# Half contractions around both stage changes, weights four groups ahead in the branch stage, a fourth gate place

### What is the reference?

```python
h = rmsnorm(x, norm_w[l])
proj = jnp.einsum('bsd,de->bse', h, w_in[l])
u_p, z_p, u_c, b_c, c_c, z_c, g_logit = jnp.split(proj, SPLIT_POINTS, axis=-1)
y_pool = causal_multiscale_pool(u_p, pool_w[l], pool_scale[l]) * jax.nn.silu(z_p)
y_conv = causal_gated_shortconv(u_c, b_c, c_c, conv_w[l], conv_b[l]) * jax.nn.silu(z_c)
ys = jnp.stack([y_pool, y_conv], axis=2)
br = jnp.einsum('bsnc,ncd->bsnd', ys, w_branch[l])
gates = jax.nn.sigmoid(g_logit.reshape(b, s, N_BRANCHES, d) + gate_b[l])
merged = jnp.sum(gates * br, axis=2)
x = x + jnp.einsum('bsd,de->bse', merged, w_out[l])
return rmsnorm(x, final_norm_w)
```

### Which lines change?

The last three gate groups (29, 30, 31) are cut along the contraction: first the lower halves of all three ("gl", 8 k-steps, result left in the gate's area), then the upper halves ("gh"), whose result VectorE adds before the sigmoid. The lower activations of the branch stage are fetched as the last "gl" group's products end, the upper ones as the last "gh" group's do. The first four branch groups are two of the lower branch and two of the upper. The first three output groups are cut in the same manner into "wl" and "wh"; "wl" waits for lower merged tiles alone. A half group's weights take half a place each, so that the two sets of four raw blocks hold four half groups or branch groups. Gate 31 lies in another area, and gates come back into four places, the fourth made of unused parts of the weights' area; a gate is fetched after the merge that frees the place four before it. The stores of gates 29 and 30 come after the fetch of the lower tiles in SyncE's queue.

```diff
@@ -49,14 +49,32 @@
     GROUPS += [("up", 2 * _G), ("up", 2 * _G + 1), ("zp", 2 * _G), ("zp", 2 * _G + 1), ("gt", _G)]
     for _p in (2 * _G, 2 * _G + 1):
         GROUPS += [("uc", _p), ("cc", _p), ("bc", _p), ("zc", _p)]
-GROUPS += [("gt", _n) for _n in range(4, 32)]
+
+
+GROUPS += [("gt", _n) for _n in range(4, 29)] + [("gl", _n) for _n in (29, 30, 31)] + [("gh", _n) for _n in (29, 30, 31)]
 NA = len(GROUPS)
 GATES = [(_n % 2, _n // 2) for _n in range(32)]
-BRANCHES = [(_n % 2, _n // 2) for _n in range(28)] + [(0, 14), (0, 15), (1, 14), (1, 15)]
+BRANCHES = ([(0, 0), (0, 1), (1, 0), (1, 1)] + [(_n % 2, _n // 2) for _n in range(4, 28)]
+            + [(0, 14), (0, 15), (1, 14), (1, 15)])
 GROUPS += [("br", _n) for _n in range(32)]
 NB = len(GROUPS)
-GROUPS += [("wo", _n) for _n in range(16)]
+GROUPS += [("wl", _n) for _n in range(3)] + [("wh", _n) for _n in range(3)] + [("wo", _n) for _n in range(3, 16)]
 NG = len(GROUPS)
+HALF_KINDS = ("gl", "gh", "br", "wl", "wh")
+
+
+PLACE, TURN, BEFORE = [], [], []
+_next, _last, _turns = 0, [None] * 4, [0] * 4
+for _g, (_k, _i) in enumerate(GROUPS):
+    _size = 1 if _k in HALF_KINDS else 2
+    assert _next % _size == 0
+    PLACE.append(_next)
+    _turns[_next] += 1
+    TURN.append(_turns[_next])
+    BEFORE.append(max((_last[_q] for _q in range(_next, _next + _size) if _last[_q] is not None), default=None))
+    for _q in range(_next, _next + _size):
+        _last[_q] = _g
+    _next = (_next + _size) % 4
 HALO_KINDS = ("up", "uc", "cc")
 
 HALOS_BEFORE = [0]
...
@@ -183,14 +201,14 @@
             return STG[:, t * TH:(t + 1) * TH]
 
         def raw(g, which, cols):
-            s = 4 * (g % 2) + RAW[which]
-            return WR[:, s * WSLOT:s * WSLOT + cols]
+            at = (4 * (PLACE[g] // 2) + RAW[which]) * WSLOT + PLACE[g] % 2 * 1024
+            return WR[:, at:at + cols]
 
         def shared(i, cols):
             return WR[:, (8 + i) * WSLOT:(8 + i) * WSLOT + cols]
 
         def wcols(g):
-            return 1024 if NA <= g < NB else 2048
+            return 1024 if GROUPS[g][0] in HALF_KINDS else 2048
 
         def weights(g, m):
             n = wcols(g)
@@ -216,16 +234,28 @@
 
             return area[:, ch * TU:(ch + 1) * TU]
 
-        GATE_BUF = [PLf, WA, WB]
-
         def gate_area(n):
-            return PLf if n < 4 else WA if n % 2 == 0 else WB
+            return PLf if n < 4 or n == 31 else WA if n % 2 == 0 else WB
 
         def gate_store(n):
 
-            return (0, n) if n < 4 else (1 + n % 2, (n - 4) // 2)
-
-        XR = [PLf, WA, WB]
+            return (0, n) if n < 4 else (0, 4) if n == 31 else (1 + n % 2, (n - 4) // 2)
+
+
+
+        SHARED3 = WR[:, 8 * WSLOT:11 * WSLOT].rearrange("q (i c) -> q i c", i=3)[:, :, 1024:2048].bitcast(F32)
+        PIECES = [WR[:, (8 + i) * WSLOT + 1024:(9 + i) * WSLOT].bitcast(F32) for i in range(3)] + [PWf[:, 512:1024]]
+        GATE_BUF = [None, WB, WA, PLf]
+
+        def gate_quadrant(n, th, ch):
+            if n % 4 == 0:
+                return PIECES[2 * ch + th]
+            return quadrant(GATE_BUF[n % 4], th, ch)
+
+        def gate_loaded(n):
+            return (32 if n % 4 == 0 else 16) * (n // 4 + 1)
+
+        XR = [WA, WB, PLf]
 
         def dest(g, th, ch):
 
...
@@ -258,20 +288,21 @@
                     t.wait_ge(pool_y, 4 * (n + 1))
 
             def activations(g, m):
-                if g < NA:
-                    if g == 0:
-                        t.wait_ge(h_sums, 16 * 5)
-                        t.wait_ge(h_copied, 16 * 2)
-                elif g < NB:
-                    t.wait_ge((ys_lo if BRANCHES[g - NA][0] == 0 else ys_hi)[m], 16)
-                elif g == NB:
-                    t.wait_ge(mg_lo[m], 16)
-                    t.wait_ge(mg_hi[m], 16)
+                kind, n = GROUPS[g]
+                if g == 0:
+                    t.wait_ge(h_sums, 16 * 5)
+                    t.wait_ge(h_copied, 16 * 2)
+                elif kind == "br":
+                    t.wait_ge((lo_in if BRANCHES[n][0] == 0 else hi_in)[m], 16)
+                elif kind == "wl":
+                    t.wait_ge(lo_in[m], 32)
+                elif kind == "wh":
+                    t.wait_ge(hi_in[m], 32)
 
             def operand(g, m, k):
-                if NA <= g < NB:
-                    return tile(8 * BRANCHES[g - NA][0] + k, m)
-                return tile(k, m)
+                kind, n = GROUPS[g]
+                upper = kind in ("gh", "wh") or kind == "br" and BRANCHES[n][0] == 1
+                return tile(8 * upper + k, m)
 
             def product(g, m, name, fresh, halo=None):
                 K = wcols(g) // 128
@@ -280,7 +311,7 @@
                 activations(g, m)
                 ins = None
                 for k in range(K):
-                    if g == NB and k == K - 1 and m == M3:
+                    if GROUPS[g][0] == "wh" and k == K - 1 and m == M3:
                         t.wait_ge(m_tiles, 16)
                     if halo is not None:
                         which, ch, first, made = halo
...
@@ -405,12 +436,18 @@
                 if g < 2:
                     a.wait_ge(rs_made, 3)
                     a.wait_ge(h_raw, 32)
-                elif g < NA + 2:
+                    return
+                kind, n = GROUPS[g - 2]
+                if kind == "gh":
+                    a.wait_ge(gh_made, 4 * (n - 28))
+                elif kind == "br":
+                    a.wait_ge(g_mul, 4 * (n + 1))
+                elif kind == "wl":
+                    a.wait_ge(xl_made, 4 * (n + 1))
+                elif kind in ("wh", "wo"):
+                    a.wait_ge(xn_made, 4 * (n + 1))
+                else:
                     a.wait_ge(c22_made, g - 1)
-                elif g < NB + 2:
-                    a.wait_ge(g_mul, 4 * (g - 2 - NA + 1))
-                else:
-                    a.wait_ge(xn_made, 4 * (g - 2 - NB + 1))
 
             def functions(g):
 
...
@@ -544,17 +586,25 @@
                     v.wait_ge(y_tap0, 2 * (n + 1))
                 elif kind == "zc":
                     v.wait_ge(y_gated, 2 * (n + 1))
-                elif kind == "gt":
+                elif kind in ("gt", "gl"):
                     buf, before = gate_store(n)
                     if before:
                         v.wait_ge(gate_out[buf], 16 * before)
                     elif n >= 4:
                         v.wait_ge(conv_y, 32)
-                elif kind == "br" and n >= 1:
+                elif kind == "gh" and n > 29:
+                    v.wait_ge(gh_made, 4 * (n - 29))
+                elif kind == "br" and n == 0:
+                    v.wait_ge(gh_made, 12)
+                elif kind == "br":
                     v.wait_ge(g_mul, 4 * n)
-                elif kind == "wo" and n == 0:
+                elif kind == "wl" and n == 0:
                     v.wait_ge(g_mul, 4 * 32)
-                elif kind == "wo":
+                elif kind == "wl":
+                    v.wait_ge(xl_made, 4 * n)
+                elif kind == "wh" and n == 0:
+                    v.wait_ge(xl_made, 12)
+                elif kind in ("wh", "wo"):
                     v.wait_ge(xn_made, 4 * n)
 
             def c12(g):
@@ -682,18 +732,24 @@
                 v.wait_ge(conv_y, 4 * (n + 1))
                 tiles_of(stg, conv_tiles)
 
-            def br_gate(g, n):
-                br, m = BRANCHES[n]
-                G = GATE_BUF[n % 3]
-                v.wait_ge(gate_in[n % 3], 16 * (n // 3 + 1))
+            def gate_add(g, n):
                 v.wait_ge(c22_made, g + 1)
                 for th in range(2):
                     for ch in range(2):
-                        q = quadrant(G, th, ch)
+                        q = quadrant(gate_area(n), th, ch)
+                        add(q, q, dest(g, th, ch)).then_inc(gh_made, 1)
+
+            def br_gate(g, n):
+                br, m = BRANCHES[n]
+                v.wait_ge(gate_in[n % 4], gate_loaded(n))
+                v.wait_ge(c22_made, g + 1)
+                for th in range(2):
+                    for ch in range(2):
+                        q = gate_quadrant(n, th, ch)
                         mul(q, q, dest(g, th, ch)).then_inc(g_mul, 1)
                 if br == 0:
                     return
-                G0 = GATE_BUF[BRANCHES.index((0, m)) % 3]
+                n0 = BRANCHES.index((0, m))
                 dst = stg
                 if m == 15:
                     v.wait_ge(pe_prod, NT * NB)
...
@@ -886,31 +944,47 @@
                     s.wait_ge(pool_tiles if kind == "zp" else conv_tiles, n + 1)
                     s.dma_start(out=ys_d[:, :, c * TH:(c + 1) * TH].rearrange("t q c -> q t c"),
                                 in_=STG3).then_inc(ys_out, 16)
-                elif kind == "gt" and n < 31:
+                elif kind == "gt":
                     gate_away(n)
+
+            def residual(n):
+                s.dma_start(out=XR[n % 3][:, 0:4 * TH], in_=x_d[n]).then_inc(xr_in[n % 3], 16)
 
```

(118 more changed lines are left out.)

3 lines of the change are left out of this document (2 added, 1 removed).

### What did one profiled run look like?

The page is one execution under the profiler, slowest core; times in us unless marked ns, Lnnn a source line. Parts: engine busy times, 40 slices in busy tenths (PEclk is TensorE's granted clock), DMA queues, the critical chain, the costliest instruction groups (busy, mean ns, idle before and its releaser), DMA issues.

```text
span 3171.1 us, 38573 instructions; the slowest of 8 cores (3145.8 to 3171.1 us)
## 1 busy us (share of the span) xinstructions
PE 2796.0 (88%) x13934; PEld 1281.3 (40%) x14218; DVE 1758.2 (55%) x2363; ACT 458.5 (14%) x688; POOL 272.5 (9%) x520
## 2 busy tenths in 40 slices
PE   0099999999999999999999999996898984999990
PEld 0044444444444444444444444442343431444440
DVE  5954555455565457455443343432688885455656
ACT  4201011111111110111111111111111110111110
POOL 0000000000000000000000000000111110000000
PEclk9599999999999999999999999998999997999995
DMA  8236555655656664654765666558898989877849
GB/s 243 33 67 116 87 98 99 103 94 92 106 91 111 98 104 86 109 95 80 145 128 126 135 132 131 133 126 224 193 196 172 202 166 234 219 182 162 173 132 343
DMA packets 151287, 441.47 MB, mean 139 GB/s; under 512 B 11584, under 2 KB 67264, under 8 KB 133440
## 3 DMA queue, kind: packets, MB, share of 16 engines
q0 software_dynamic: 74304, 237.01, 46.7%
q1 hardware_dynamic: 76800, 201.98, 19.2%
HBM read 583.52 MB, written 92.41 MB: 213 GB/s over the span
## 4 chain that ended last, share of the span: by engine, by line
PE 82%; DMA 6%; DVE 5%; SPq 4%; issue 2%; ACT 0%; DVEq 0%; ACTq 0%; POOLq 0%
PE ps L293 80%; DMA WR<-wbr 3%; SPq L927 2%; DMA BIG<-x 1%; DVE PL L803 1%; SPq L873 1%; SPq L910 1%; PE ps L354 1%; DVE BIG L488 1%; PE ps L288 1%; DVE BIG L856 1%; DMA mg_hold<-STG 1%; SPq L906 1%; DMA BIG<-ys_hold 1%; DVE BIG L491 0%
## 5 line engine op out<-in xcount | busy, mean ns | idle before, releaser
L293 PE MATMUL ps<-BIG,WR 128*128 128x512 bf16 x12264 | 2759.8, 381 | 131.3 <-DMA BIG<-mg_hold 48.0
L293 PEld LDWEIGHTS ps<-BIG,WR 128*128 128x128 bf16 x12544 | 1225.1, 98 | 1626.8 <-issue 168.9
L488 DVE TENSOR_TENSOR WR<-WR 128x2048 bf16<-128x2048 bf16 (+1 forms) x384 | 408.0, 1085 | 73.7 <-PE ps L288 42.4
L488 DVE TENSOR_TENSOR BIG<-ps,SV 128x512 f32<-128x512 f32 x304 | 202.5, 687 | 378.9 <-PE ps L293 357.8
L288 PE MATMUL ps<-hh,WR 128*128 128x16 bf16 x1536 | 262.2, 171 | 88.6 <-DVE WR L491 84.2
L972 POOL DMA_DIRECT2D WR<-win x320 | 169.0, 531 | 1875.5 <-PE ps L293 1758.5
L491 DVE TENSOR_TENSOR WR<-WR 128x2048 bf16<-128x2048 bf16 (+1 forms) x256 | 277.2, 1083 | 27.5 <-DMA WR<-wbr 27.5
L456 ACT ACTIVATE SV<-ps 128x512 f32<-128x512 f32 x128 | 76.4, 597 | 1233.3 <-PE ps L293 1026.8
L568 DVE TENSOR_TENSOR SV<-SV,ps 128x512 f32<-128x512 f32 x128 | 87.6, 685 | 273.3 <-ACT SV L480 273.3
L488 DVE TENSOR_TENSOR SV<-ps,SV 128x512 f32<-128x512 f32 x192 | 127.7, 686 | 136.8 <-PE ps L293 122.6
L576 DVE TENSOR_TENSOR SV<-SV,ps 128x512 f32<-128x512 f32 x128 | 87.8, 686 | 198.9 <-PE ps L293 188.7
(11 more groups left out here) (68 smaller groups left out, 676.1 us busy)
## 6 DMA issues: line engine op xcount, KB each, us to landing
WR<-win POOLq DMA_DIRECT2D x320, 512.0 KB, 6.5
WR<-wbr POOLq DMA_DIRECT2D x128, 256.0 KB, 8.3
WR<-wo POOLq DMA_DIRECT2D x64, 512.0 KB, 9.8
gate_hold<-BIG SPq DMA_DIRECT2D x28, 1024.0 KB, 3.9
BIG<-x SPq DMA_DIRECT2D x26, 1024.0 KB, 25.9
BIG<-gate_hold SPq DMA_DIRECT2D x21, 1024.0 KB, 14.1
ys_hold<-STG SPq DMA_DIRECT2D x16, 896.0 KB, 11.8
BIG<-ys_hold SPq DMA_DIRECT2D x14, 1024.0 KB, 18.4
```

The costliest lines, as they stand in the source:

```text
L293: ins = t.matmul(bank(g, name)[:, 0:TH], w[:, k * 128:(k + 1) * 128], operand(g, m, k), start=fresh and k == 0, stop=k == K - 1, skip_grou ...
L488: return v.tensor_tensor(out=out, in0=in0, in1=in1, op=ALU.add)
```

### How fast was the old version?

| | |
|---|---|
| time, median of 3 runs | 3164.28 us (3163.81 to 3166.57) |
| the profiled execution's own time | 3172.69 us |
| its span (core 4, the slowest) | 3171.1 us |
| TensorE matmul busy | 2796.0 us, 88% |
| VectorE busy | 1758.2 us, 55% |
| ScalarE busy | 458.5 us, 14% |
| weights' queue (software dynamic) | 237.01 MB, 46.7% of 16 DMA engines |
| the other queue (hardware dynamic) | 201.98 MB, 19.2% |
| chain that ended last | TensorE 82%, DMA 6%, VectorE 5%, SyncE's queue 4% |

### What was expected?

TensorE was taken to bound the kernel, except at the two stage changes and in the branch stage, where transfers bound it. 20 + 30 + 12 = 62 us off 3164.3 gave 3102 us, range 3072 to 3140.

### Did it help?

New time over old: 0.9855, so faster.

The change made the kernel faster: the ratio of its runs to those of the kernel before is 0.9855, 95% interval 0.9825 to 0.9885. On 3164.3 us that is 46 us less (36 to 55), about 3118 us.

The account below looks back on a forecast made before the run.

Parts of the forecast that it names:

- branch stage: Branch stage: weights four groups ahead and a fourth gate place take out latency, not bytes; with DMA engines at 0.92, 12 us.
- The direction: Whole kernel: faster with chance 0.93, within 0.2% with 0.03, slower with 0.04.
- first stage change: Gates to branches: lower tiles fetched while three upper halves, 36 us, still run; 20 of the 47 us gained.
- second stage change: Branches to output: three lower halves, 36 us, no longer wait for last gate, merge and upper tiles; 30 of 48 us.
- the way to a slower kernel: Both stage changes: deeper weight fetches delay tile and gate loads, extra VectorE work stalls half groups; about 3175 us.
- The queue's order: Second stage change: the second residual behind the upper tiles in the queue stays as a cost; no separate size.
- The fourth gate place: Branch stage: with weights four groups ahead it takes the latency out, not the bytes; 12 us for both together.
- The extra VectorE work: Three extra eviction passes at each stage change and four adds per upper half should fit beside TensorE.

### Why was the prediction right in its sum and wrong in its terms?

The prediction was 62 us off, to 3102 us, within 3072 to 3140; measured were 46 us off (36 to 55), about 3118 us. The direction held. The three terms were 20 us for the first stage change, 30 for the second, 12 for the branch stage. The stage times, read between ScalarE's copies of the product M3 of two groups (their marks) as the mean of eight cores, gave 12.4, 3.1 and 34.8.

**The main cause of the measured gain** is that a branch group's weights may be fetched four groups ahead instead of two. With that put alone on the kernel before, the ratio was 0.9867 (0.9819 to 0.9915), and the full change has 0.9855 (0.9825 to 0.9885). Before, VectorE stood 38.9 us between 2280 and 2620 us for branch weights, TensorE behind it, and the branch stage took 365.8 us where full rate is 326.4. With the weights alone, six cores took 326.3 to 329.4 us; the other two, at a lower granted clock, took 350.6 and 350.8 without waiting for weights.

**The step that failed on the branch stage** is its price. The prediction held that earlier weights take the latency out and not the bytes, and with the DMA engines 0.92 busy took 12 us; it measured 34.8. It read the busy share of the DMA engines as nearness to their limit. In the stretch itself the share was 0.93 both before and after, while TensorE went from 1284 matmuls in 320 us to 1297 in 280, and the traffic from 192 to 214 GB/s. The stage was bound by how early the weights were asked for. With places for two groups, the last two of a group's four weight blocks were asked for a median of 12.1 and 11.5 us before VectorE was ready to use them, 7.6 at least (core 4), and landed after a median of 8.5 and 8.7 us, 16.5 at most: the median fits and the late ones don't. With places for four groups they were asked for some 35 us ahead. Landing took no less then, 11.0 and 11.4 us, and nobody waited. The 24.5 us of waits that the prediction listed for this stage were too few as well: over the eight cores TensorE stood idle for 30.5 us of it, and slower matmuls took another 8.9, at a granted clock of 0.98 where the kernel after has 1.00 (0.97 to 1.00 by core, and 0.99 to 1.00).

**The second stage change** was taken at 30 us, on the argument that three lower halves, 36 us of work, need not wait for the last merge and the upper tiles. That step failed, not only in size. The halves did fill the wait (48.0 us for merged tiles became 17.9, though 16.6 came back behind the second residual), but the stretch from branch 31 to output group 3 went only from 134.3 to 131.2 us; with the weights and gate places of the change and whole groups it took 121.4, and 135.0 when halves were put on those. Taking the halves out of the full change brought 123.4 us there and the ratio to 0.9831 (0.9812 to 0.9851).

The traces show four things behind this. The fetch of the lower tiles began later, not earlier: it waits for the store of merged block 13, and since a half group takes half a place, the first output weights were asked for 2 us ahead of that store where whole groups ask for them 10 us behind it. The store landed after 13.6 us instead of 5.7, and the fetch began 14.8 us before branch 31's mark instead of 22.7 (with and without halves on early weights, mean of eight cores). The prediction had named weights queued ahead of tile loads as the way to a slower kernel and then gave it no part in this term. That these weights held the store up is read from the order of events; no run moved them alone. Second, the DMA engines already ran at 0.93 to 0.98 from 2600 to 2680 us without halves, so there was little idle transfer time for the halves to use. Third, the halves need their residuals inside the congested stretch. Fourth, TensorE, stopped again and again, worked through the spells of low clock that whole groups spend standing still: slower matmuls took 8.5 us of the stretch instead of 2.2, at the same mean granted clock of 0.86. The queue's order was named in the prediction as what would stay, and was real, but with residuals 1 and 2 fetched first the stretch was still 127.1 us and the ratio 0.9852: the wait moved to the upper tiles.

**The first stage change** was taken at 20 us, with the reason that its 48 us before the change leave the DMA engines half idle. The mechanism was right and the size too large: it measured 12.4. Four traces with halves took 177.2 to 183.6 us from gate group 28 to branch 4, and three with whole groups and early weights 194.6 to 195.8: 15 us on the means (180.5 and 195.1). Of that, 4.7 us came back in the branch stage (331.0 against 326.3 us): early in it each core waited once or twice, 0.5 to 8.1 us in all, for VectorE's weight sums, and VectorE had stood before for a gate on two cores (8.0 and 2.9 us), and on core 4 for the store of a merged block (5.2 us). Early weights may have cost this stretch 5 us (190.4 in the one trace before, 195.1 in the mean of three), which the prediction did not count. The order of the queue does not set the rest: with the upper tiles fetched ahead of gates 1 and 2, TensorE's longest wait fell from 13.4 to 8.3 us (mean of eight cores) and the stretch only from 178.0 to 177.2. That bytes set it is argued, not shown.

**The fourth gate place**, put on the early weights, left the ratio where it was (0.9876 against 0.9867). **The extra VectorE work**, which was forecast to fit beside TensorE, was put to no run of its own; no wait in these traces points at it. **The way to a slower kernel** that was named, weights queued ahead of tiles and gates, may be those 5 us at the first change and is the likeliest cause of the late lower tiles at the second; it never came near its price.

Two of the terms were wrong by 20 us and more, in opposite directions, and the sum hid it: that the time came out inside the range was luck as far as these two terms go. Left open is why early weights shorten the second change by 9 us (134.3 to 125.3), and the fourth gate place perhaps by 4 more; no run took these apart. The traces say where the 9 us lie: the seven lower tiles took 63.7 us from first issue to last landing before and 56.4 with early weights, and were first asked for 19.5 and 21.9 us before branch 31's mark. One trace of eight cores stands behind each stage time, and the same code at the first change gave 178.0 to 183.6 us, so differences under about 5 us between stretches are not sure.

### What carries over to other kernels?

Ask of a slow stage whether its loads are issued early enough before you ask whether the DMA engines are full: if the engine that waits is released by loads whose landing time is near their lead, more lead is the cure, and a busy share of 0.93 is no argument against it. A split of work that lets compute run during a refill paid here where the transfers could start earlier, into time in which they were half idle (12 to 15 us). Where they were already at 0.93 to 0.98 it chopped one wait into many. Look too at what else the split sets off: smaller groups asked for their weights sooner, and the store that the refill waited for then landed 8 us later. Time each part of a bundled change alone: here one part alone reached the ratio of the whole, one was worth nothing that could be measured, and one cost 8 to 14 us of its stretch.

### What did the runs show of the hardware?

- The same DMA busy share, 0.93, stood beside 192 and 214 GB/s on one core, in one stage of two kernels, and 1.02 beside 214 GB/s with early weights alone (2300 to 2560 us, core 4).
- SyncE's queue can be held by its own transfers. Before the change the seven fetches of lower merged tiles of 1 MB each, of which one alone took 33.3 us to issue, kept it for 53.5 us (core 4, from 2621.29 us), and what stood behind them was issued only then. The Trainium skill, "DMA: Bandwidth & Descriptors", section "Issuing engines are not separate DMA queues", says that transfers of all issuing engines interleave on the same 16 DMA engines. The store of merged block 13 from SyncE's queue, which landed after 5.7 us ahead of GpSimd's weights and after 13.6 us behind them, fits that.
- Waits that were split up left slower matmuls between them: with 41.6 us in seven waits (24.1 and 17.5 us by releaser) TensorE ran 324 matmuls in 120 us at 0.242 us of busy time each, with one wait of 35.1 us it ran 382 at 0.221. The granted clock was 0.83, 0.86 and 0.80 in the three windows of 40 us in the first case, and 0.67 (mostly idle), 0.91 and 1.00 in the second.
